# Moving a gate product and an embedding add from GpSimd to VectorE in the short attention phases

**Trace summary.** One profiled execution on the slowest core, in us unless ns is written; L12 is line 12 of the kernel. 1 busy time (PEld: TensorE's weight loads), 2 busy tenths in 40 slices (PEclk: granted clock), 3 DMA queues, 4 the chain that ended last, 5 costly groups with the idle time before them and its releaser, 6 DMA issues.

```text
span 2182.2 us, 36537 instructions; the slowest of 8 cores (2172.9 to 2182.2 us)
## 1 busy us (share of the span) xinstructions
PE 1999.0 (92%) x9428; PEld 897.0 (41%) x9428; DVE 1559.0 (71%) x2140; ACT 874.1 (40%) x1631; POOL 1021.4 (47%) x1200
## 2 busy tenths in 40 slices
PE   6999999999999999999999977889896877989896
PEld 2444444544444444444444432334342323334343
DVE  4777355873568735676456899999757999989666
ACT  3342033420334203432043654545444655556442
POOL 3231002310023100321002887888867899899861
PEclk9999999999999999999999998999998998989998
DMA  7689554995548945589455887888765787789774
GB/s 149 152 126 135 73 82 78 135 125 76 89 84 132 129 67 88 89 124 129 63 83 111 160 168 140 160 165 174 151 162 116 158 164 145 152 164 193 157 201 144
DMA packets 360309, 283.29 MB, mean 130 GB/s; under 512 B 306352, under 2 KB 308656, under 8 KB 358832
## 3 DMA queue, kind: packets, MB, share of 16 engines
q1 hardware_dynamic: 330112, 166.97, 35.3%
q0 software_dynamic: 30000, 113.98, 34.9%
HBM read 313.06 MB, written 33.55 MB: 159 GB/s over the span
## 4 chain that ended last, share of the span: by engine, by line
PE 66%; DVE 12%; issue 8%; POOL 5%; DMA 4%; ACT 3%; SPq 1%; DVEq 0%; POOLq 0%; ACTq 0%
PE ps L770 9%; PE ps L811 9%; PE ps L805 9%; PE ps L829 9%; PE ps L957 6%; PE ps L842 5%; PE ps L919 3%; PE ps L986 3%; DVE BP L1374 3%; POOL HTO L1576 3%; PE ps L972 2%; PE ps L939 2%; DVE BP L1378 2%; PE ps L863 2%; DMA AT_ALL<-MISC 2%
## 5 line engine op out<-in xcount | busy, mean ns | idle before, releaser
L1576 POOL TENSOR_TENSOR HTO<-BP 128x512 bf16<-128x512 f32 (+1 forms) x480 | 428.0, 908 | 128.3 <-DVE BP L1371 82.6
L1457 POOL DMA_DIRECT2D RING<-wts x172 | 94.2, 549 | 792.9 <-PE ps L811 209.0
L1133 ACT ACTIVATE ps<-ps 128x512 f32<-128x512 f32 (+3 forms) x640 | 319.1, 520 | 285.4 <-PE ps L919 282.6
L1374 DVE TENSOR_TENSOR_SCAN BP<-ps,BP,CST 128x512 f32<-128x512 f32 x256 | 313.4, 1266 | 24.6 <-POOL HTO L1576 18.1
L919 PE MATMUL ps<-XK,MISC 128*128 128x512 bf16 (+3 forms) x640 | 208.6, 358 | 94.6 <-DVE BP L1374 55.7
L957 PE MATMUL ps<-HTA,RING 128*128 128x512 bf16 x1024 | 266.0, 396 | 6.5 <-DVE HTA L1204 5.4
L1371 DVE TENSOR_TENSOR_SCAN BP<-ps,CST 128x512 f32<-128x512 f32 (+3 forms) x256 | 195.4, 805 | 61.3 <-ACT ps L1133 57.9
L829 PE MATMUL ps<-XK,RING 128*128 128x512 bf16 x1024 | 223.0, 379 | 3.0 <-DVE XK L1314 2.6
L939 PE MATMUL ps<-AT_ALL,GV 128*128 128x512 bf16 (+3 forms) x640 | 160.0, 366 | 31.6 <-DMA AT_ALL<-MISC 16.6
L1485 POOL TENSOR_TENSOR SQQ<-SQQ 128x512 f32<-128x512 f32 x105 | 135.3, 1289 | 95.7 <-ACT SQQ L1055 94.5
L1106 ACT ACTIVATE SI<-ps 128x512 f32<-128x512 f32 x64 | 38.2, 597 | 328.2 <-PE ps L842 326.4
(11 more groups left out here) (126 smaller groups left out, 3257.2 us busy)
## 6 DMA issues: line engine op xcount, KB each, us to landing
RING<-wts POOLq DMA_DIRECT2D x140, 512.0 KB, 7.0
RING<-wb SPq DMA_DIRECT2D x104, 512.0 KB, 4.4
wb<-wts POOLq DMA_DIRECT2D x48, 512.0 KB, 11.0
RING<-wb SPq DMA_DIRECT2D x61, 320.0 KB, 3.8
RING<-wts POOLq DMA_DIRECT2D x32, 320.0 KB, 4.3
y<-H SPq DMA_DIRECT2D x32, 256.0 KB, 2.6
AT_ALL<-HTO SPq DMA_TRANSPOSE x288, 3.2
H<-x SPq DMA_DIRECT2D x8, 512.0 KB, 16.6
```

Source lines behind the costliest of these rows:

```text
L1133: act.activation(out=z, in_=z, func=AF.Sigmoid, scale=-float(SCALE)).then_inc(*done("sn_made", u))
L1374: dve.tensor_tensor_scan(out=P3[:, ii, 0:512][:, ::-1], data0=PS[u % Z_RING][:, :], data1=MASK, initial=P3[:, ii, 512:513], op0=ALU.mult, ...
L1576: pool.tensor_tensor(out=AA[u % (2 * AA_PAIRS)][:, c0:], in0=before, in1=left, op=ALU.subtract).then_inc(*done("a_made", u))
```

**Starting point.**

- time, median of 3: 2187.24 us (2186.98 to 2187.72)
- profiled execution: its time: 2183.27 us
- its span, slowest core: 2182.2 us
- TensorE busy: 1999.0 us (92%)
- VectorE busy: 1559.0 us (71%)
- GpSimd busy: 1021.4 us (47%)
- ScalarE busy: 874.1 us (40%)
- chain that ended last: PE 66%, DVE 12%, issue 8%, POOL 5%, DMA 4%, ACT 3%

**Computes.**

```python
def stick_breaking(q, k, v):          # blocks of 128 queries, strictly causal
    ...
        z = jnp.einsum('bthd,bshd->bhts', qb, kb).astype(jnp.float32) * scale
        log_beta = jnp.where(causal, jax.nn.log_sigmoid(z), -jnp.inf)
        log_1m = jnp.where(causal, jax.nn.log_sigmoid(-z), 0.0)
        suffix = lax.cumsum(log_1m, axis=3, reverse=True) - log_1m
        a = jnp.exp(log_beta + suffix).astype(vb.dtype)
        outs.append(jnp.einsum('bhts,bshd->bthd', a, vb))

def reference(...):
    h = x                              # (8, 2048, 1024) f32
    for i in range(4):
        hn = rmsnorm(h, norm_g[i])
        if i < 2:
            mix = gmlp_mixer(hn, ...)
        else:
            ...                        # k, v once, from h after layer 1
            qg = hn @ b_w_in[j]
            q, gate = jnp.split(qg, 2, axis=-1)
            q = q.reshape(B, S, B_HEADS, B_HEAD_DIM)     # 8 heads of 128
            o = stick_breaking(q, k_sh, v_sh).reshape(B, S, B_WIDTH)
            mix = (o * jax.nn.silu(gate)) @ b_w_out[j]
        h = h + mix
        h = h + jax.nn.sigmoid(h @ ple_gate_w[i]) * (p[i] @ ple_w[i])
    return rmsnorm(h, final_g)
```

**Change tried.** In phases 2, 3 and 7 the silu product is a VectorE instruction that reads the gate straight from its PSUM bank, ScalarE's copy falls away, and the bank comes free after the product. In phases 1, 2 and 6 (phase 7 was so before) the embedding's add to the residual is VectorE's. The durations that `schedule` assumes for both operations are set anew, so the order of the queues is computed anew.

```diff
--- before.py
+++ after.py
@@ -230,6 +230,8 @@
     return units
 
 
+VECTOR_SILU = (2, 3, 7)
+VECTOR_PLE = (1, 2, 6, 7)
 PE_PIECES = ("q", "g", "out", "gate", "pin", "ms", "bc")
 NORM_ORDER = [NB0 + 1, NB0 + 2, NB0 + 3, NB0 + 4, NB0 + 5, NB0 + 6, NF0, NB0 + 7, NF0 + 1, NF0 + 2, NF0 + 3]
 BEFORE_NORM = dict(zip(NORM_ORDER, [NB0] + NORM_ORDER[:-1]))
@@ -355,9 +357,11 @@
                 op((k, b, hd, 0), "PE", dur, ready, ("load", "QG", b, hd), free, rank=rank, bank="take", since=by(rank))
                 op((k, b, hd, 1), "PE", dur, (k, b, hd, 0), rank=rank - 500.0, lag=FAR, bank=(k, b, hd, 0))
             op(("qcopy", b, hd), "ACT", 0.6, ("q", b, hd, 1), rank=0.0, frees=("q", b, hd, 0))
-            op(("gsig", b, hd), "ACT", 1.2, ("g", b, hd, 1), ("sg", (m - 1) // 8, (m - 1) % 8) if m else None,
-               rank=0.3, frees=("g", b, hd, 0))
-            op(("sg", b, hd), "POOL", 1.25, ("gsig", b, hd), ("og", (m - 3) // 8, (m - 3) % 8) if m >= 3 else None, rank=0.6)
+            on_vector = b in VECTOR_SILU
+            op(("gsig", b, hd), "ACT", 0.6 if on_vector else 1.2, ("g", b, hd, 1), ("sg", (m - 1) // 8, (m - 1) % 8) if m else None,
+               rank=0.3, frees=None if on_vector else ("g", b, hd, 0))
+            op(("sg", b, hd), "DVE" if on_vector else "POOL", 0.64 if on_vector else 1.27, ("gsig", b, hd),
+               ("og", (m - 3) // 8, (m - 3) % 8) if m >= 3 else None, rank=0.6, frees=("g", b, hd, 0) if on_vector else None)
             op(("og", b, hd), "DVE", 0.68, ("V", u1 // 4, 1), ("sg", b, hd), ("lv", 1, 3, 1) if m == 2 else None,
                ("out", (m - OG_RING) // 8, 7, 1) if m >= OG_RING else None, rank=0.6)
         for d in range(8):
@@ -378,7 +382,8 @@
             op(("pin", b, d), "PE", 0.5, ("gate", b, d, 1), ("embed", b), rank=rank - 400.0, bank="take",
                lag=FAR if b < 7 else HOP)
             op(("bmul", b, d), "DVE", 0.68, ("esig", b, d), ("pin", b, d), rank=0.6, frees=("pin", b, d))
-            op(("hple", b, d), "POOL" if b < 7 else "DVE", 1.31 if b < 7 else 0.7, ("bmul", b, d), rank=0.6)
+            on_vector = b in VECTOR_PLE
+            op(("hple", b, d), "DVE" if on_vector else "POOL", 0.66 if on_vector else 1.27, ("bmul", b, d), rank=0.6)
         op(("embed", b), "POOL", 0.8, ("pin", b - 1, 7) if b else None, rank=1.0, lag=9.0)
     for n in NORM_ORDER:
         o = BEFORE_NORM[n] if BEFORE_NORM[n] in NORM_ORDER else None
@@ -664,7 +669,11 @@
 
     def ple_made(b, d):
 
-        return at("last_ple" if b == 7 else "bh_ple", b, d)
+        return at("vector_ple" if b in VECTOR_PLE else "bh_ple", b, d)
+
+    def silu_made(b, hd):
+
+        return at("vector_silu" if b in VECTOR_SILU else "sg_made", b, hd)
 
     def added(n, k):
 
@@ -958,7 +967,7 @@
                                stop=kk == 7, skip_group_check=True)
                 if kk == 7:
                     i_.then_inc(*done(k + "_acc", b, hd))
-            free[pb] = at("q_made", b, hd) if k == "q" else at("gcopy_made", b, hd)
+            free[pb] = at("q_made", b, hd) if k == "q" else silu_made(b, hd) if b in VECTOR_SILU else at("gcopy_made", b, hd)
 
         def mix_out(b, d, part):
 
@@ -1143,9 +1152,10 @@
             m = b * 8 + hd
             act.wait_ge(*at("g_acc", b, hd))
             if m:
-                act.wait_ge(*at("sg_made", (m - 1) // 8, (m - 1) % 8))
+                act.wait_ge(*silu_made((m - 1) // 8, (m - 1) % 8))
             act.activation(out=SIG, in_=PS[bank_of["g", b, hd]][:, :], func=AF.Sigmoid).then_inc(*done("gsig_made", b, hd))
-            act.copy(out=GF[:, :], in_=PS[bank_of["g", b, hd]][:, :]).then_inc(*done("gcopy_made", b, hd))
+            if b not in VECTOR_SILU:
+                act.copy(out=GF[:, :], in_=PS[bank_of["g", b, hd]][:, :]).then_inc(*done("gcopy_made", b, hd))
 
         def embed_sigmoid(b, d):
             act.wait_ge(*at("bgate_acc", b, d))
@@ -1383,7 +1393,7 @@
 
             m = b * 8 + hd
             dve.wait_ge(*at("o_acc", last_unit[m] // 4, 0))
-            dve.wait_ge(*at("sg_made", b, hd))
+            dve.wait_ge(*silu_made(b, hd))
             if m >= OG_RING:
                 dve.wait_ge(*at("bout_acc", (m - OG_RING) // 8, 7))
             if m == 2:
@@ -1396,6 +1406,14 @@
             dve.wait_ge(*at("bout_acc", b, d))
             dve.tensor_tensor(out=hv, in0=hv, in1=PS[bank_of["out", b, d]][:, :], op=ALU.add).then_inc(*done("bh_out", b, d))
 
+        def silu(b, hd):
+            m = b * 8 + hd
+            dve.wait_ge(*at("gsig_made", b, hd))
+            if m >= 3:
+                dve.wait_ge(*at("og_made", (m - 3) // 8, (m - 3) % 8))
+            dve.tensor_tensor(out=SG[m % 3], in0=SIG, in1=PS[bank_of["g", b, hd]][:, :], op=ALU.mult) \
+                .then_inc(*done("vector_silu", b, hd))
+
         def embed_product(b, d):
             s = sig_of(b, d)
             dve.wait_ge(*at("bsig_made", b, d))
@@ -1405,12 +1423,12 @@
         def embed_add(b, d):
             hv = H4[:, group(b), d, :]
             dve.wait_ge(*at("bmul_made", b, d))
-            dve.tensor_tensor(out=hv, in0=hv, in1=sig_of(b, d), op=ALU.add).then_inc(*done("last_ple", b, d))
+            dve.tensor_tensor(out=hv, in0=hv, in1=sig_of(b, d), op=ALU.add).then_inc(*done("vector_ple", b, d))
 
         def norm_mean(n):
             mean(n, bank_of["ms", n])
 
-        does = {"remain": remain, "og": gate_head, "bh": add_out, "bmul": embed_product, "hple": embed_add,
+        does = {"remain": remain, "sg": silu, "og": gate_head, "bh": add_out, "bmul": embed_product, "hple": embed_add,
                 "add": add_square, "eps": norm_mean, "diag": diagonal, "hn": normalise}
         for x in order["DVE"]:
             does[x[0]](*x[1:])
```

**Forecast.** The prediction took TensorE to set the pace in the light phases, lacking mostly attention weights. Gains of 2 (phases 2 and 3), 1 (phase 7) and 2 us (clock) sum to 5 us, from 2187.2 to 2182 us, range 2173 to 2192.

**After the run.** New time over old: 1.0029, so close to no change.

The changed kernel takes 2192.86 us, median of 10 executions, where the kernel before takes 2187.87 us in the same sets of runs. The ratio is 1.0029, with a 95% interval of 1.0016 to 1.0041: slower by 0.29%, about 6.3 us (the two medians themselves lie 5.0 us apart). Two of the ten executions took 2453 and 2461 us, with one die at a granted clock of 0.83 to 0.85, and do not enter the ratio. The forecast was 2182 us, with a range up to 2192 us.

A forecast was written before the change was run, and what follows sets the result against it.

The forecast's parts named there:

- VectorE's free time of 20 and 33 us: Phases 2 and 3: VectorE has this much free in 95 and 73 us, against some 11 us of moved work.
- a third of the gain, 1.1 us: Phases 2 and 3: a third of 3.2 us counted back for moved pieces ahead of scans in VectorE's queue, leaving 2 us.
- The price as a share of the gain: Phases 2 and 3: VectorE's queue delays priced as a third of the 3.2 us taken off GpSimd's chain.
- About 0.69 us a piece on VectorE: Phases 2 and 3: VectorE does each moved silu product or embedding add in about 0.69 us, some 11 us.
- GpSimd's pieces on the chain are worth 3.2 us: Light phases: three GpSimd pieces ahead of late transposes, 1.27, 0.69 and 1.23 us, delay the weights TensorE awaits.
- 2 us from a higher clock: Phases 2 and 3: fewer gaps keep TensorE above its granted 0.93 to 0.95, estimated to gain 2 us.
- At most 1 us of gain in phase 7: Phase 7: TensorE idles only 2.6 us in 76 us, so moving the silu products gains at most 1 us.
- the rest of the order moves a few us either way: Heavy phases: the order made anew with slightly other durations can move them by a few us either way.
- The way to slower that was named: Fuller phases: gate's bank waits behind VectorE's scans, some 16 times 0.4 us; with worse order 2193 us; slower 0.24.

**Why the prediction was wrong.**

**The main cause.** The moved work lengthened VectorE's queue exactly where the light phases hang on it. With both operations moved (and the assumed durations of before for what stays on GpSimd), phases 2 and 3 took 183.6 us instead of 179.6 us (means over the cores); with the same order of queues and the same banks but only 16 of 512 columns in the moved VectorE instructions, which leaves most of the silu product and the add out, they took 179.5 us. So these 4.1 us are VectorE's time, with the later release of the gate's bank and the contention with GpSimd that come with it. The whole kernel's ratio to the kernel before went from 1.0031 (1.0019 to 1.0042) to 1.0008 (0.9996 to 1.0019) by this thinning, so the larger part of the loss, about three quarters by the middle of these two intervals, is VectorE's time. What remains, about 0.1%, is in line with the 2.6 us by which the newly computed order lengthens the end.

**The moved work fits into VectorE's free time of 20 and 33 us in those phases, and only a third of the gain, 1.1 us, is counted back for delays in its queue: this step failed.** The count-back was far too small: both phases together became about 4 us longer instead of 2 us shorter. Free time of a phase is not free time at the place where the work comes. At the end of phase 2 VectorE runs without a listed pause from 1533.0 to 1567.4 us on core 1: scans, five moved adds, two silu products (6.1 us together), and last the norm's multiplications that release the next phase's projections. Each moved piece delays all behind it. Counted from the first scan of the phase, these multiplications ended after 91.2 us before and after 93.8 us in the changed kernel, in the mean over the cores, and after 90.2 us with the moved work thinned to 16 columns; the phase took 98.2, 101.2 and 97.4 us. Of the free time that the average counted, 6.2 us lie right after that point, where VectorE waits for the projections. (The windows behind the 20 and 33 us were misplaced; at the true bounds of the two phases it was 18 and 37 us on the same core, which does not change the step.)

**The price as a share of the gain: the wrong form, because the price is not linear.** With the silu product alone phases 2 and 3 took 178.5 us, with the add alone 179.8 us, with both 183.6 us, where the kernel before took 179.6 us. It depends on the sum of all that was moved. The likely reason is that the small pauses of the kernel before (0.8, 0.5 and 2.6 us ahead of scans at the end of phase 2) absorb one kind of work and not both, and that the adds make the silu product, which frees a bank, come later; the runs show the lengths and the later product, not how much each pause absorbed.

**About 0.69 us a piece on VectorE: right for the silu product, too little for the add.** The silu product, with one input in PSUM, took 0.65 to 0.69 us. The embedding add has both inputs in SBUF, and those moved by the change took 0.82 us in the mean and up to 2.11 us. Which of them were long can be read from the order of starts on core 1 of the changed kernel (start, us, engine, line; L1426 is the moved add, L1594 GpSimd's subtraction of a unit):

```profile
1543.58 0.66 DVE L1426 TENSOR_TENSOR H<-H,SI 128x512 f32<-128x512 f32 x1
1543.87 1.28 POOL L1594 TENSOR_TENSOR HTO<-BP 128x512 bf16<-128x512 f32 x1 [1.12 <-DVE BP L1384]
...
1547.42 1.04 POOL L1594 TENSOR_TENSOR MISC<-BP 128x512 bf16<-128x512 f32 x1 [0.80 <-DVE BP L1384]
1547.72 1.29 DVE L1426 TENSOR_TENSOR H<-H,SIGX 128x512 f32<-128x512 f32 x1
```

The add that starts ahead of GpSimd's subtraction takes 0.66 us and the subtraction 1.28 us instead of 1.04 us; the add that starts during one takes 1.29 us. The three adds that stand last ahead of the norm at the end of phase 2 took 1.29, 0.98 and 1.17 us, 1.5 us more than three at 0.66 us. Thinned to 16 columns such an add took 0.15 us at its shortest and 0.78 us in the place where the full one took 1.29 us, so what it pays there is a wait, not work. The Trainium skill, page "SBUF — State Buffer", section "Who interferes with whom", says that a VectorE instruction with two SBUF inputs contends with a GpSimd instruction that reads SBUF, and that the order of issue decides who blocks. The trace agrees, with 0.15 against 0.78 us for one and the same 16-column form, and with the two pairs above.

**GpSimd's pieces on the chain are worth 3.2 us: the mechanism was there, smaller, and it bought nothing.** TensorE's wait for transposed weights at the end of phase 3 fell from 7.4 to 6.0 us in the mean over the cores. At the end of phase 2 the last wait for weights merely changed its name: it lasted 4.8 us before and 4.3 us after on core 1, but VectorE's product of attention output and gate ended it instead of the transposes. With the moved work nearly gone from both engines, phases 2 and 3 were 0.1 us shorter than before, and the norm's multiplications still ended 4.7 us of waiting (2.5 us before), as TensorE had run out of work earlier there. The Trainium skill, page "Perfetto Trace Analysis", section "Optimizing Scalar/DVE Operations", warns that moving work between GpSimd and VectorE might not help, as they share a read port. Here it did not help; how much of the price was the port and how much the place in the queue was not measured apart. The add alone, which is what meets GpSimd at the port, cost 0.2 us in the two phases.

**2 us from a higher clock: absent.** The granted clock on core 1 was 0.95 in phase 2 before and after, and 0.94 and then 0.96 in phase 3, where TensorE's busy time fell by 0.4 us only.

**At most 1 us of gain in phase 7, and the rest of the order moves a few us either way: wrong side.** Phase 7 and the tail became 3.7 us longer together. In the new order 28 instead of 42 of the 64 matmuls of the last output projection stand ahead of the last value matmuls. In the kernel with both moved and the durations of before, TensorE idled 4.2 us for the last transposes on core 1 and had 36 matmuls left instead of 22. With the moved work thinned in this same order, phase 7 and the tail together were 2.6 us longer than before, against 4.0 us at full width. With the assumed durations alone changed and no work moved they were 1.9 us longer, though 42 matmuls stayed ahead there. So most of the loss at the end goes with the new order, but which part of the order costs it stays open.

**The way to slower that was named, the gate's bank coming free only when VectorE reaches the silu product: on the path, in phase 3.** TensorE waited 2.2 us for the silu product in phases 2 and 3 in the changed kernel, nearly all of it in phase 3, where the chain of waits passes through it and where the phase grew by 1.5 us; the wait for ScalarE's copy, 0.4 us before, fell away. With the silu product alone moved this wait was 0.6 us and these phases did not become longer at all. So the bank is a part of the main cause, through VectorE's queue, and not a cause of its own. The forecast's 2193 us for this way lies at the measured 2192.86 us, but that is luck: it was reckoned from 16 bank waits of 0.4 us and a worse order, and not from the delay of the norm, which was the larger part.

**Phase 1.** It was 2.3 us longer in the profiled execution of the changed kernel, with no work moved there. The kernel with the changed durations and nothing moved showed 0.6 us, and the one with everything moved and the durations of before was as slow as the change (1.0031 against 1.0029). So phase 1 was no part of the measured loss that can be told from noise.

**What to carry to other kernels.**

Before work goes to an engine with free time, look at the place and not at the phase: list the engine's instructions over the last microseconds before a phase boundary, and count only pauses that lie ahead of what the next phase waits for. Price two moves together, not one by one, since each alone may fit in pauses that the two overfill. Where a scheduler orders the queues anew from assumed durations, compare what fills the last wait of the kernel in both orders, and measure the new order with no work moved: that alone made the end 1.9 us longer here.

**What the runs showed of the hardware.**

A VectorE add with both inputs in SBUF that started while GpSimd was at work took up to 2.11 us instead of 0.66 us, and even at 16 columns up to 1.27 us instead of 0.15 us. Where the add started first, it took 0.66 us and GpSimd's subtraction 1.28 us instead of 1.04 us. The multiplication of the same width with one input in PSUM never took more than 0.69 us. The Trainium skill, page "SBUF — State Buffer", section "Who interferes with whom", says that a VectorE instruction with at most one SBUF input, outside the two-port modes, does not contend with GpSimd; the 24 silu products of 0.65 to 0.69 us agree.
